# First product of a two-stack transformer kernel: weight block 0 split in halves, seven input chunks on another queue, one wait for each operand

## The chip, the core and the metric

The kernel runs on one core of one Trainium2 chip. A core has a matmul engine (TensorE, PE, with its weight loads shown as PEld), VectorE (DVE), ScalarE (ACT), GpSimd (POOL) and SyncE (SP), each with its own queue of instructions, and 16 DMA engines that they share. The metric is the device time of one execution in microseconds; the kernel before has a median of 3343.8 us over three runs (3342.38 to 3344.1). Lower is better.

## The reference, cut to what matters

```python
def reference(x, norm_g, w_in, w_out, ...):        # x (1, 1024, 1024), float32
    x = first_block(x, ...)                        # two hybrid layers, a final rmsnorm
    return second_block(x, ...)                    # two layers of attention and FFN

def hybrid_layer(x, norm_g, w_in, ...):
    h = rmsnorm(x, norm_g)                         # x * rsqrt(mean(x * x) + eps) * norm_g
    proj = jnp.einsum("bsd,de->bse", h, w_in)      # this document is about its first columns
    ...
```

## The kernel before

Activations lie transposed: eight chunks of 128 features by 1024 positions (`xt`). The weights come as a stream of blocks of 128 x 1024; block n holds, for 128 output features, the weights of all eight input chunks. "Product n" is the matrix product with block n.

A product is made in three parts, for precision. The input is split into a rounded part and a rest (`in_hi`, `in_lo`), and so is the weight block (`w_hi`, `w_lo`). Per chunk PE does three pairs of matmuls (L954), a pair covering 2 x 512 positions: w_hi with in_hi, w_hi with in_lo, w_lo with in_hi. A product is 8 chunks x 3 = 24 pairs.

Who makes what, at the start of the program:

- SyncE loads weight blocks 0 and 1 into the two slots of `w_raw` (L616). It issues block 1 only when input chunk 3 has landed, and block 2 when block 0 is split.
- ScalarE's queue issues the parameters (L1603) and all eight input chunks (L1605), then loads its function table, and makes `in_hi` of each chunk as it lands (L1455), scaled by the first norm's gains. After that it makes the squares of the eight chunks (L1461), the first into SBUF, the others into PSUM.
- GpSimd rounds weight block 0 into `w_hi` in one operation (L869), later block 1 into `w_hi` and `w_lo` (L873, L876). From block 2 on it works in halves of 512 (L751, L754).
- VectorE makes `w_lo` of block 0 (L2283), then the eight `in_lo` (L2038), then adds up the squares in seven additions (L2048), each for the running sum in SBUF and one square in PSUM.
- PE begins product 0 when the weight block is fully split, and begins each chunk when its `in_lo` is there (`before_chunk`). After nine pairs of product 1 it makes the row sums of the squares (L1003), 16 small matmuls, for which it waits for VectorE's last addition (`acc_ready`). From them VectorE makes the factor of the norm; PE spreads it (L1020) after 21 pairs of product 1, ScalarE copies it into `rfac` (L1487), and with it VectorE takes the products out of PSUM (L2013).

The order of the work is written out by hand, engine by engine, and semaphores tie the engines together: `hi_ready` and `lo_ready` count the input parts, `w_split` the weight blocks that are split, `pool_own` GpSimd's own operations, `taken` the products that VectorE has taken out.

Of the kernel before, what the change touches and what calls it, by code (L numbers as in the profile page):

```python
# [29 lines left out]
F32 = mybir.dt.float32  # L30
# [5 lines left out]
P = 128  # L36
# [242 lines left out]
def build(nc, x_in, w_in, w_ffn, par_in, lam_in, rpb_in, c_ident, c_rope, c_gqa, c_na, c_ret, c_alibi, out):  # L279
    ctx = ExitStack()  # L280
    with ctx:
# [188 lines left out]
        pool_scaled = signal("pool_scaled")  # L470
        out_ready = signal("out_ready")
        out_sem = signal("out_sem")
        dve_own = ctx.enter_context(nc.semaphore("dve_own"))
        dve_step = ctx.enter_context(nc.semaphore("dve_step"))
        pool_own = ctx.enter_context(nc.semaphore("pool_own"))
# [131 lines left out]
        def _(sp):  # L607
            def load(pair, first):
                for j in range(2):
                    if first and j:  # L610

                        sp.wait_ge(x_in_sem[3].handle, 16)
                    if not first:

                        sp.wait_ge(w_split.handle, pair * 2 + (j - 1))
                    sp.dma_start(w_raw[:, j, :], w_in[bass.ds(pair * 2 + j, 1), :, :].rearrange("a p n -> (a p) n")  # L616
                                 ).then_inc(raw_in[j].handle, 16)
# [98 lines left out]
        def _(pool):  # L716
# [131 lines left out]
            def rest_of_down(l, p, i):  # L848
# [11 lines left out]
                else:  # L860
# [5 lines left out]
            pool.wait_ge(pool_own, 1)  # L866

            pool.wait_ge(raw_in[0].handle, 16)
            pool.tensor_tensor(w_hi[:, 0, :], w_raw[:, 0, :], ones[:, 0:1].broadcast_to([P, KC * P]),  # L869
                               ALU.mult).then_inc(pool_own, 2)  # L870
            pool.wait_ge(w_split.handle, 1)
            pool.wait_ge(raw_in[1].handle, 16)
            pool.tensor_tensor(w_hi[:, 1, :], w_raw[:, 1, :], ones[:, 0:1].broadcast_to([P, KC * P]),  # L873
# [48 lines left out]
        @block.tensor  # L922
        def _(pe):
            def product(stack, l, n, hi, lo, chunks=KC, k0=0, before_chunk=None, between=(), after_output=False,
                        read=None, reads=(), ready=(), free=None, bank=None, order=None):

                if isinstance(n, tuple):
                    n, j = n  # L930
                    w_index, w_slot, w_k = n - (KC if after_output else 0), j, 0
                else:
                    j = n % 2
                    w_index, w_slot, w_k = weights_of(stack, n)

                if not ready:
                    pe.wait_ge(w_split.handle, w_split.at(stack, l, w_index + 1))

                pe.wait_ge(taken.handle, taken.at(stack, l, n - 1 if free is None else free))
                i, at = 0, [(2 * b + 1) * 3 * chunks // max(1, len(between)) // 2 for b in range(len(between))]  # L940
                for turn, k in enumerate(order or range(chunks)):
                    if before_chunk:
                        before_chunk(turn)
                    for chunk, split, count in ready:
                        if chunk == k:
                            pe.wait_ge(split.handle, split.at(stack, l, count))
                    for w, parts in ((w_hi, (hi, lo)), (w_lo, (hi,))):
                        for part in parts:
                            for b, work in zip(at, between):
                                if b == i and work:  # L950
                                    work()
                            i += 1
                            for h in range(2):
                                last = pe.matmul(ps[:, (2 * j if bank is None else bank) + h, :], w[:, w_slot, (w_k + k) * P:(w_k + k + 1) * P],  # L954
                                                 part[:, k0 + k, h * HALF:(h + 1) * HALF],
                                                 start=(turn == 0 and w is w_hi and part is hi),
                                                 stop=(turn == chunks - 1 and w is w_lo))
                    if k in reads:
                        last.then_inc(read.handle, 1)
                last.then_inc(done.handle, 1)  # L960
# [237 lines left out]

            for l in range(DEPTH):
                block_of = lambda n, **k: product(0, l, n, in_hi, in_lo, **k)  # L1200

                def evacuated(n):
                    pe.wait_ge(taken.handle, taken.at(0, l, n))

                block_of(0, before_chunk=chunk_wait(0, l, -8))

                def sums():
                    pe.wait_ge(acc_ready.handle, acc_ready.at(0, l, 0))
                    row_sums(st[:, ACC, :])

                if l:
                    sums()
                block_of(1, between=[None, None if l else sums, None, lambda: spread(diag_ready.at(0, l, 1), to=(4, 5))])

                if l:
                    pe.wait_ge(acc_x_ready.handle, acc_x_ready.at(0, l, 0))
                block_of(2, free=0, bank=6)
                block_of(3)
                for n in (4, 5, 6):
                    block_of(n)  # L1220
                evacuated(4)
                turn_values(0, l, 0, st[:, 8, :])
                block_of(7)

                pe.wait_ge(vt_taken.handle, vt_taken.at(0, l, 2))
                steps = attention(0, l, "gqa", 0, 0, 0,
                                  lambda t, kt: st[:, 18, kt * P + HD * (t % 2):kt * P + HD * (t % 2 + 1)], HD)
                block_of(8)
                for n in range(9, 19):
                    block_of(n, between=share("gqa", steps, n - 9))  # L1230
                for n in range(19, 23):
                    block_of(n)

                pe.wait_ge(conv_ready.handle, conv_ready.at(0, l, 1))
                for h in range(2):
                    for c in range(2):
                        last = pe.matmul(ps[:, 4 + h, :], ones[:, :], st[:, 12 + c, h * HALF:(h + 1) * HALF],
                                         start=(c == 0), stop=(c == 1))
                last.then_inc(mean_ready.handle, 1)
                block_of(23)  # L1240
                block_of(24)

                pe.wait_ge(lnsq_sum.handle, lnsq_sum.at(0, l, 1))
                row_sums(st[:, 14, :])

                pe.wait_ge(mixed_out.handle, mixed_out.at(0, l, NB))
                block_of(25, between=[None, lambda: spread(diag_ready.at(0, l, 2), DIAG_LN)])
                block_of(26)
                pe.wait_ge(fac_ready.handle, fac_ready.at(0, l, 2))
                block_of(27, between=[None, lambda: evacuated(27), lambda: turn_values(0, l, 2, st[:, 8, :])],  # L1250
                         read=first_read, reads=(3,))

                def turn_last_values():
                    evacuated(28)
                    turn_values(0, l, 4, st[:, 9, :])

                wait = chunk_wait(0, l, 0)
                block_of(28, chunks=4, before_chunk=wait)
                block_of(29, chunks=4, between=[turn_last_values])
                pe.wait_ge(vt_taken.handle, vt_taken.at(0, l, 6))  # L1260
                steps = attention(0, l, "na", ag["pieces"], ag["groups"], NB,
                                  lambda t, kt: st[:, 21 + kt // 4, (kt % 4) * 256 + t * HD:(kt % 4) * 256 + (t + 1) * HD],
                                  HD)
                for n in range(30, 35):
                    block_of(n, chunks=4, between=share("na", steps, n - 30))
                block_of(35, chunks=4)

                block_of(36, chunks=4, k0=4, before_chunk=chunk_wait(0, l, 4))
                for n in range(37, 44):
                    block_of(n, chunks=4, k0=4, read=tail_read, reads=range(3) if n == 43 else ())  # L1270
# [179 lines left out]
        def _(act):  # L1450
# [150 lines left out]
                return [lambda u=u: step(u) for u in range(STEPS)]  # L1601

            act.dma_start(par[:, 0:NPAR], par_in).then_inc(par_in_sem.handle, 16)  # L1603
            for c in range(KC):
                act.dma_start(xt[:, c, :], x_in[c, :, :]).then_inc(x_in_sem[c].handle, 16)  # L1605

            act.wait_ge(pool_own, 1)
            act.activation(small[:, 96:97], ones[:, 0:1], ACT.Exp)
# [387 lines left out]
        def _(dve):  # L1996
# [154 lines left out]
            def attention(stack, l, kind, p0, g0, r0, bias, finish):  # L2151
# [87 lines left out]
                def step(u):  # L2239
# [34 lines left out]
                    if kind == "gqa" and u % 4 == 3 and u < len(units):  # L2274
# [4 lines left out]


            dve.engine_nop().then_inc(taken.handle, 2)
            dve.wait_ge(pool_own, 3)
            dve.tensor_tensor(w_lo[:, 0, :], w_raw[:, 0, :], w_hi[:, 0, :].bitcast(F32), ALU.subtract  # L2283
                              ).then_inc(w_split.handle, 1)
            for c in range(KC):
                split_lo(0, 0, -8, lambda c: xt[:, c, :], lambda c: par[:, O_FIRST + c:O_FIRST + c + 1], chunks=[c])
            for c in range(1, KC):
                sum_squares(c + 1, c, bank=4 + 2 * (c % 2))
            dve.wait_ge(const_in.handle, 16)
# [739 lines left out]
```

## Time and profile before

| | before |
|---|---|
| median of three runs | 3343.8 us |
| the profiled execution | 3344.28 us |
| its span, first to last instruction | 3342.4 us |
| mean granted clock of TensorE in it | 0.994 |
| busy: PE, PEld, VectorE, ScalarE, GpSimd | 98%, 80%, 64%, 34%, 45% |

The times come from runs without the profiler, the span from one profiled execution. A busy share is an average over 3342 us; the change lies in the first 40 us, which are 1.2% of the span, so it is the waits and the order of time of that stretch that tell about it, and the shares don't. In the order of time neighbours of one kind are put together with their count; an idle time stands in brackets with the instruction that ended it. GpSimd's spans are rough.

### The profile page before, as it was taken

To read this page: it belongs to the slowest core of one execution; us is meant where nothing else is said; L and a number is where in the kernel's file an instruction comes from. 1 tells how busy PE (TensorE), PEld (TensorE's weight loads), DVE (VectorE), ACT (ScalarE), POOL (GpSimd) and SP (SyncE) were. 2 spreads that over 40 slices of the span, in tenths; PEclk is the share of its full clock that TensorE was granted. 3 is DMA by queue.
4 is the path that set the end of the run, shared out by engine and by line. 5 is a ranking of instruction groups with operands and counts; after the bars stand their busy time and mean duration, and the time that the engine had idled before them with its cause. 6 is when DMAs were issued, how large, how long until landed. Compare 5 with 4: busy or idle time off the path is not lost. (4 is left out here: it accounts for less than half of the span.)

```text
span 3342.4 us, 43883 instructions
## 1 busy us (share of the span) xinstructions
PE 3271.5 (98%) x17076; PEld 2680.6 (80%) x17076; DVE 2132.6 (64%) x3009; ACT 1149.6 (34%) x2094; POOL 1503.2 (45%) x967
## 2 busy tenths in 40 slices
PE   8999999999999999999999999999999999999997
PEld 7778778878778888777888888889887778888886
DVE  5777645777647233878667685631458776676656
ACT  2230352130353001565333344510027543333454
POOL 4535324535414433326565554443332375655443
PEclk9999999999999999999999999999999999999998
DMA  4112103112101111103223354311120122223642
GB/s 159 39 34 86 60 20 92 47 33 81 66 14 45 57 39 39 51 9 119 103 95 109 109 217 164 117 44 58 32 70 7 66 99 107 101 99 127 238 155 88
DMA packets 98883, 275.17 MB, mean 82 GB/s; under 512 B 22912, under 2 KB 23296, under 8 KB 89216
## 3 DMA queue, kind: packets, MB, share of 16 engines
q1 hardware_dynamic: 76448, 241.20, 20.7%
q10 hardware_dynamic: 22240, 31.27, 2.9%
q8 instruction: 135, 2.21, 0.3%
q14 instruction: 60, 0.49, 0.1%
HBM read 214.24 MB, written 58.98 MB: 82 GB/s over the span
## 5 line engine op out<-in xcount | busy, mean ns | idle before, releaser
L1433 PE MATMUL ps<-sl_r,sl_r 128*128 128x512 f32 x5544 | 1265.9, 390 | 6.4 <-DVE sl_r L2667 3.4
L1433 PEld LDWEIGHTS ps<-sl_r,sl_r 128*128 128x128 f32 x5544 | 1041.9, 188 | 229.1 <-DVE sl_r L2667 5.0
L751 POOL TENSOR_TENSOR w_hi<-w_raw,ones_r 128x512 fp32r<-128x512 f32 x220 | 282.4, 1284 | 860.9 <-PE ps L954 844.6
L954 PE MATMUL ps<-in_hi,w_hi 128*128 128x512 f32 x1920 | 613.8, 401 | 15.6 <-DVE in_lo L2038 10.0
L954 PE MATMUL ps<-in_hi,w_lo 128*128 128x512 f32 x1920 | 598.7, 393 | 0.0
L954 PE MATMUL ps<-in_lo,w_hi 128*128 128x512 f32 x1920 | 598.0, 393 | 0.0
L954 PEld LDWEIGHTS ps<-in_hi,w_hi 128*128 128x128 f32 x1920 | 347.9, 189 | 102.5 <-issue 34.8
L954 PEld LDWEIGHTS ps<-in_lo,w_hi 128*128 128x128 f32 x1920 | 358.8, 188 | 76.4 <-issue 1.4
L954 PEld LDWEIGHTS ps<-in_hi,w_lo 128*128 128x128 f32 x1920 | 357.6, 188 | 75.2 <-issue 1.4
L844 POOL TENSOR_TENSOR sl_r<-sl,sl_r 128x1024 fp32r<-128x1024 f32 x92 | 249.3, 2722 | 313.0 <-ACT sl_r L1811 300.2
L754 POOL TENSOR_TENSOR w_lo<-w_raw,w_hi 128x512 fp32r<-128x512 f32 x220 | 337.0, 1532 | 17.3
L2679 DVE TENSOR_TENSOR sl_r<-raw_pair,sl_r 128x1024 fp32r<-128x1024 f32 x88 | 211.9, 2446 | 157.2 <-ACT sl_r L1811 157.2
L2013 DVE TENSOR_TENSOR st<-ps,rfac 128x1024 f32<-128x1024 f32 x88 | 107.4, 1223 | 248.3 <-PE ps L954 228.8
L1827 ACT ACTIVATE ps<-ps 128x512 f32<-128x512 f32 x204 | 118.7, 582 | 355.9 <-PE ps L1433 355.8
L819 POOL TENSOR_TENSOR sl<-raw_pair 128x1024 f32<-128x1024 f32 (+1 forms) x68 | 175.4, 2580 | 103.8 <-DVE sl_r L2741 73.0
L1556 ACT ACTIVATE st<-ps 128x384 f32<-128x384 f32 (+3 forms) x256 | 122.9, 480 | 257.5 <-PE ps L1115 257.4
L2354 DVE SCALAR_TENSOR_TENSOR st<-st,cur 128x1023 f32<-128x1023 f32 (+14 forms) x128 | 190.2, 1486 | 2.0
L1811 ACT ACTIVATE sl_r<-sl 128x1024 fp32r<-128x1024 f32 (+1 forms) x136 | 139.5, 1027 | 50.0 <-POOL sl L819 21.5
L1735 ACT ACTIVATE mask_gqa<-ps 128x128 bf16<-128x128 f32 x64 | 16.8, 278 | 403.4 <-PE ps L1343 379.2
L988 PE MATMUL ps<-w_hi,in_hi 128*128 128x256 f32 x512 | 146.1, 285 | 1.1 <-DVE st L2013 1.1
L988 PE MATMUL ps<-w_hi,in_lo 128*128 128x256 f32 x512 | 144.9, 283 | 0.0
L988 PE MATMUL ps<-w_lo,in_hi 128*128 128x256 f32 x512 | 144.8, 283 | 0.0
(247 smaller groups left out, 4328.8 us busy)
## 6 DMA issues: line engine op xcount, KB each, us to landing
w_raw<-w_in SPq DMA_DIRECT2D x136, 512.0 KB, 3.3
raw_pair<-w_ffn SPq DMA_DIRECT2D x68, 1024.0 KB, 5.4
sl<-op_kept SPq DMA_DIRECT2D x70, 512.0 KB, 5.1
op_kept<-sl SPq DMA_DIRECT2D x44, 512.0 KB, 2.9
op_kept<-st SPq DMA_DIRECT2D x22, 512.0 KB, 2.7
x_put_away<-xt SPq DMA_DIRECT2D x16, 512.0 KB, 7.8
xt<-x_put_away SPq DMA_DIRECT2D x16, 512.0 KB, 10.1
op_kept<-st SPq DMA_DIRECT2D x22, 256.0 KB, 2.0
```

The costliest lines, as they stand in the source:

```text
L751: pool.tensor_tensor(w_hi[:, j, cols], w_raw[:, j, cols], ones[:, 0:1].broadcast_to([P, HALF]), ALU.mult).then_inc(pool_own, 1)
L754: rest = pool.tensor_tensor(w_lo[:, j, cols], w_raw[:, j, cols], w_hi[:, j, cols].bitcast(F32), ALU.subtract)
L819: pool.tensor_tensor(s13.rearrange("p (a n) -> p a n", a=2)[:, :, 0:w], a21[:, 0:w].unsqueeze(1).broadcast_to([P, 2, w]), raw[:, HALF:3 * ...
L844: pool.tensor_tensor(to, pair_sums(p)[i], sl_r[:, RING[p % 2][hi], :].bitcast(F32), ALU.subtract).then_inc(pair_sum_lo.handle, 1)
L954: last = pe.matmul(ps[:, (2 * j if bank is None else bank) + h, :], w[:, w_slot, (w_k + k) * P:(w_k + k + 1) * P], part[:, k0 + k, h * HAL ...
L988: last = pe.matmul(out, x[:, k, tokens], w[:, 0:2, k * P:(k + 1) * P], start=(k == 0 and b % 2 == 0 and x is in_hi and w is w_hi), stop=(k ...
L1433: last = pe.matmul(ps[:, to[name], :], ring(sl_r, p, wp[w])[:, k * P:(k + 1) * P], part, start=(name in ("P1", "P5") and k == 0 and wp is ...
L1556: act.activation(turned_buffer(kind, g)[:, 0:w], ps[:, 6, 0:w], ACT.Copy).then_inc(turned_out.handle, 1)
L1811: act.activation(to, source, ACT.Copy).then_inc(pair_hi.handle, 1)
L1827: act.activation(to, ps[:, of, :], ACT.Copy).then_inc(carried.handle, 1)
L2354: return dve.scalar_tensor_tensor(acc[:, a:b], source[:, a + d:b + d], weight, acc[:, a:b], ALU.mult, ALU.add)
L2679: dve.tensor_tensor(lo, source, hi.bitcast(F32), ALU.subtract).then_inc(pair_lo.handle, 1)
```

## The change

Four things are edited. (1) GpSimd rounds weight block 0 in two halves of 512 (chunks 0 to 3, chunks 4 to 7) and signals each. (2) VectorE makes `w_lo` of block 0 in two halves as well, behind `in_lo` of chunk 0 and behind `in_lo` of chunk 1; the first half has a semaphore of its own, `first_lo`. (3) ScalarE's queue issues the parameters and chunk 0 alone; SyncE's queue issues chunks 1 to 7 between weight block 0 and the wait for chunk 3. (4) In product 0 of the first layer PE no longer waits for the whole block and for each `in_lo` at the head of its chunk; it waits ahead of each pair of matmuls for what the pair reads: `in_hi` and the half of `w_hi`, then `in_lo`, then the half of `w_lo`. The second layer keeps the old waits.

```diff
@@ -470,6 +470,7 @@
         pool_scaled = signal("pool_scaled")
         out_ready = signal("out_ready")
         out_sem = signal("out_sem")
+        first_lo = ctx.enter_context(nc.semaphore("first_lo"))
         dve_own = ctx.enter_context(nc.semaphore("dve_own"))
         dve_step = ctx.enter_context(nc.semaphore("dve_step"))
         pool_own = ctx.enter_context(nc.semaphore("pool_own"))
@@ -608,6 +609,8 @@
             def load(pair, first):
                 for j in range(2):
                     if first and j:
+                        for c in range(1, KC):
+                            sp.dma_start(xt[:, c, :], x_in[c, :, :]).then_inc(x_in_sem[c].handle, 16)
 
                         sp.wait_ge(x_in_sem[3].handle, 16)
                     if not first:
@@ -866,8 +869,10 @@
             pool.wait_ge(pool_own, 1)
 
             pool.wait_ge(raw_in[0].handle, 16)
-            pool.tensor_tensor(w_hi[:, 0, :], w_raw[:, 0, :], ones[:, 0:1].broadcast_to([P, KC * P]),
-                               ALU.mult).then_inc(pool_own, 2)
+            for h in range(2):
+                cols = slice(h * HALF, (h + 1) * HALF)
+                pool.tensor_tensor(w_hi[:, 0, cols], w_raw[:, 0, cols], ones[:, 0:1].broadcast_to([P, HALF]),
+                                   ALU.mult).then_inc(pool_own, 1)
             pool.wait_ge(w_split.handle, 1)
             pool.wait_ge(raw_in[1].handle, 16)
             pool.tensor_tensor(w_hi[:, 1, :], w_raw[:, 1, :], ones[:, 0:1].broadcast_to([P, KC * P]),
@@ -922,7 +927,7 @@
         @block.tensor
         def _(pe):
             def product(stack, l, n, hi, lo, chunks=KC, k0=0, before_chunk=None, between=(), after_output=False,
-                        read=None, reads=(), ready=(), free=None, bank=None, order=None):
+                        read=None, reads=(), ready=(), free=None, bank=None, order=None, split_waits=False):
 
 
 
@@ -933,7 +938,7 @@
                     j = n % 2
                     w_index, w_slot, w_k = weights_of(stack, n)
 
-                if not ready:
+                if not ready and not split_waits:
                     pe.wait_ge(w_split.handle, w_split.at(stack, l, w_index + 1))
 
                 pe.wait_ge(taken.handle, taken.at(stack, l, n - 1 if free is None else free))
@@ -1202,7 +1207,29 @@
                 def evacuated(n):
                     pe.wait_ge(taken.handle, taken.at(0, l, n))
 
-                block_of(0, before_chunk=chunk_wait(0, l, -8))
+                def first_rounded(k):
+
+                    if k % 4 == 0:
+                        pe.wait_ge(pool_own, k // 4 + 2)
+                    pe.wait_ge(hi_ready.handle, hi_ready.at(0, 0, k - 7))
+
+                def first_rest(k):
+
+                    pe.wait_ge(lo_ready.handle, lo_ready.at(0, 0, k - 7))
+
+                def first_weights_rest(k):
+
+                    if k == 0:
+                        pe.wait_ge(first_lo, 1)
+                    if k == 4:
+                        pe.wait_ge(w_split.handle, w_split.at(0, 0, 1))
+
+                if l:
+                    block_of(0, before_chunk=chunk_wait(0, l, -8))
+                else:
+                    block_of(0, split_waits=True,
+                             between=[lambda k=k, work=work: work(k) for k in range(KC)
+                                      for work in (first_rounded, first_rest, first_weights_rest)])
 
                 def sums():
                     pe.wait_ge(acc_ready.handle, acc_ready.at(0, l, 0))
@@ -1601,8 +1628,7 @@
                 return [lambda u=u: step(u) for u in range(STEPS)]
 
             act.dma_start(par[:, 0:NPAR], par_in).then_inc(par_in_sem.handle, 16)
-            for c in range(KC):
-                act.dma_start(xt[:, c, :], x_in[c, :, :]).then_inc(x_in_sem[c].handle, 16)
+            act.dma_start(xt[:, 0, :], x_in[0, :, :]).then_inc(x_in_sem[0].handle, 16)
 
             act.wait_ge(pool_own, 1)
             act.activation(small[:, 96:97], ones[:, 0:1], ACT.Exp)
@@ -2279,11 +2305,13 @@
 
 
             dve.engine_nop().then_inc(taken.handle, 2)
-            dve.wait_ge(pool_own, 3)
-            dve.tensor_tensor(w_lo[:, 0, :], w_raw[:, 0, :], w_hi[:, 0, :].bitcast(F32), ALU.subtract
-                              ).then_inc(w_split.handle, 1)
             for c in range(KC):
                 split_lo(0, 0, -8, lambda c: xt[:, c, :], lambda c: par[:, O_FIRST + c:O_FIRST + c + 1], chunks=[c])
+                if c < 2:
+                    cols = slice(c * HALF, (c + 1) * HALF)
+                    dve.wait_ge(pool_own, c + 2)
+                    dve.tensor_tensor(w_lo[:, 0, cols], w_raw[:, 0, cols], w_hi[:, 0, cols].bitcast(F32), ALU.subtract
+                                      ).then_inc((first_lo, w_split.handle)[c], 1)
             for c in range(1, KC):
                 sum_squares(c + 1, c, bank=4 + 2 * (c % 2))
             dve.wait_ge(const_in.handle, 16)
```

On VectorE, from the program's start: `w_lo` is the rest of the weight block, `in_lo` that of an input chunk, `st` the sum of squares. Before:

```order
L2283 TENSOR_TENSOR w_lo<-w_raw,w_hi 128x1024 [waits pool_own]
L2038 SCALAR_TENSOR_TENSOR in_lo<-xt,par,in_hi 128x1024 [waits hi_ready] x8
L2048 TENSOR_TENSOR st<-st,ps 128x1024 [waits squared]
L2048 TENSOR_TENSOR st<-st,ps 128x1024 [waits squared,dve_own] x6
```

After:

```order
L2064 SCALAR_TENSOR_TENSOR in_lo<-xt,par,in_hi 128x1024 [waits hi_ready]
L2313 TENSOR_TENSOR w_lo<-w_raw,w_hi 128x512 [waits pool_own]
L2064 SCALAR_TENSOR_TENSOR in_lo<-xt,par,in_hi 128x1024 [waits hi_ready]
L2313 TENSOR_TENSOR w_lo<-w_raw,w_hi 128x512 [waits pool_own]
L2064 SCALAR_TENSOR_TENSOR in_lo<-xt,par,in_hi 128x1024 [waits hi_ready] x6
L2074 TENSOR_TENSOR st<-st,ps 128x1024 [waits squared]
L2074 TENSOR_TENSOR st<-st,ps 128x1024 [waits squared,dve_own] x6
```

The operation on `w_lo` of 1024 has become two of 512, which stand behind the first and the second `in_lo`. Nothing else on VectorE has moved.

On PE, the first chunks of product 0. Before:

```order
L954 MATMUL ps<-in_hi,w_hi 128x512 [waits lo_ready,taken,w_split]
L954 MATMUL ps<-in_hi,w_hi 128x512
L954 MATMUL ps<-in_lo,w_hi 128x512 x2
L954 MATMUL ps<-in_hi,w_lo 128x512 x2
L954 MATMUL ps<-in_hi,w_hi 128x512 [waits lo_ready]
L954 MATMUL ps<-in_hi,w_hi 128x512
L954 MATMUL ps<-in_lo,w_hi 128x512 x2
L954 MATMUL ps<-in_hi,w_lo 128x512 x2
```

After:

```order
L959 MATMUL ps<-in_hi,w_hi 128x512 [waits hi_ready,pool_own,taken]
L959 MATMUL ps<-in_hi,w_hi 128x512
L959 MATMUL ps<-in_lo,w_hi 128x512 [waits lo_ready]
L959 MATMUL ps<-in_lo,w_hi 128x512
L959 MATMUL ps<-in_hi,w_lo 128x512 [waits first_lo]
L959 MATMUL ps<-in_hi,w_lo 128x512
L959 MATMUL ps<-in_hi,w_hi 128x512 [waits hi_ready]
L959 MATMUL ps<-in_hi,w_hi 128x512
L959 MATMUL ps<-in_lo,w_hi 128x512 [waits lo_ready]
L959 MATMUL ps<-in_lo,w_hi 128x512
L959 MATMUL ps<-in_hi,w_lo 128x512 x2
L959 MATMUL ps<-in_hi,w_hi 128x512 [waits hi_ready]
```

The matmuls stand in the same order. The wait at the head of a chunk was for `lo_ready` and has become one for `hi_ready`; waits for `lo_ready` and for the halves of the weight rest stand inside the chunk.

On SyncE, from the program's start. Before:

```order
L616 DMA w_raw<-w_in 128x1024
L616 DMA w_raw<-w_in 128x1024 [waits x_in3]
L660 UNCONDITIONAL_BRANCH
L660 ISA
L616 ISA [waits w_split]
```

After:

```order
L619 DMA w_raw<-w_in 128x1024
L613 DMA xt<-x_in 128x1024 x7
L619 DMA w_raw<-w_in 128x1024 [waits x_in3]
L663 UNCONDITIONAL_BRANCH
L663 ISA
L619 ISA [waits w_split]
L619 DMA w_raw<-w_in 128x1024
```

Seven transfers of input chunks stand between weight block 0 and the wait for chunk 3. On ScalarE's queue the issues of L1605 are one instead of eight, and nothing else has moved there.

## Rows read from the trace of the kernel before

**Rows 1.** The page's first part, PE: busy us (share of span) and instructions.

```profile
PE 3271.5 (98%) x17076; PEld 2680.6 (80%) x17076; DVE 2132.6 (64%) x3009; ACT 1149.6 (34%) x2094; POOL 1503.2 (45%) x967
```

**Rows 2.** Waits, 0 to 45 us: who waited for whom, us in total, times, longest.

```profile
PE ps L954 <- DVE in_lo L2038: 9.6, 1, 9.6
...
PE ps L1003 <- DVE st L2048: 2.0, 1, 2.0
...
ACT in_hi L1455 <- DMA xt<-x_in: 1.2, 1, 1.2
```

**Rows 3.** Order of time, from 0 us: start us, us, engine, line, operation, count.

```profile
1.18 4.26 ACTq L1605 DMA_DIRECT2D xt<-x_in  x8
...
5.15 1.89 POOL L869 TENSOR_TENSOR w_hi<-w_raw,ones_r 128x1024 fp32r<-128x1024 f32 x1 [4.05 <-DMA w_raw<-w_in]
...
5.48 1.28 ACT L1608 ACT_TABLE_LOAD   x1 [5.48 <-issue]
...
6.88 8.29 ACT L1455 ACTIVATE in_hi<-xt,par 128x1024 fp32r<-128x1024 f32 x7
...
7.07 1.23 DVE L2283 TENSOR_TENSOR w_lo<-w_raw,w_hi 128x1024 fp32r<-128x1024 f32 x1 [7.07 <-POOL w_hi L869]
...
8.21 8.46 DVE L2038 SCALAR_TENSOR_TENSOR in_lo<-xt,par,in_hi 128x1024 fp32r<-128x1024 f32 x7
...
11.48 1.05 PE L954 MATMUL ps<-in_hi,w_lo 128*128 128x512 f32 x2
...
12.34 0.92 PE L954 MATMUL ps<-in_hi,w_hi 128*128 128x512 f32 x2
...
16.73 1.90 POOL L873 TENSOR_TENSOR w_hi<-w_raw,ones_r 128x1024 fp32r<-128x1024 f32 x1 [9.70 <-DMA w_raw<-w_in]
...
17.59 2.11 DVE L2038 SCALAR_TENSOR_TENSOR in_lo<-xt,par,in_hi 128x1024 fp32r<-128x1024 f32 x1 [0.92 <-ACT in_hi L1455]
...
18.71 3.27 POOL L876 TENSOR_TENSOR w_lo<-w_raw,w_hi 128x1024 fp32r<-128x1024 f32 x1
...
19.63 8.74 DVE L2048 TENSOR_TENSOR st<-st,ps 128x1024 f32<-128x1024 f32 x7
...
28.43 2.14 PE L1003 MATMUL ps<-ones_r,st 128*128 128x1 f32 x16 [1.97 <-DVE st L2048]
```

**Rows 4.** Transfers of chunks 0, 1, 7 (last: us to landing); queues, 3 to 4 us; SyncE.

```profile
xt<-x_in ACTq DMA_DIRECT2D x1, 512.0 KB, 5.1
...
xt<-x_in ACTq DMA_DIRECT2D x1, 512.0 KB, 5.9
...
xt<-x_in ACTq DMA_DIRECT2D x1, 512.0 KB, 11.4
...
q1 hardware_dynamic: 74, 0.30, 73.5%
...
q10 hardware_dynamic: 67, 0.07, 19.7%
...
10.17 1.05 SPq L616 DMA_DIRECT2D w_raw<-w_in  x2
```

**Rows 5.** Order of time, 61 to 66 us, GpSimd and VectorE; source view of L797.

```profile
61.75 1.04 POOL L751 TENSOR_TENSOR w_hi<-w_raw,ones_r 128x512 fp32r<-128x512 f32 x1 [6.11 <-PE ps L954]
...
62.87 2.34 POOL L754 TENSOR_TENSOR w_lo<-w_raw,w_hi 128x512 fp32r<-128x512 f32 x1
...
64.10 2.19 DVE L2336 TENSOR_TENSOR st<-st 128x1024 f32<-128x1024 f32 x1
...
65.17 2.02 POOL L751 TENSOR_TENSOR w_hi<-w_raw,ones_r 128x512 fp32r<-128x512 f32 x1
...
L797 POOL TENSOR_TENSOR w_lo<-w_raw,w_hi x4: 2398/2403/2408, 1128.3 to 2420.7; 128x1024 fp32r<-128x1024 f32 x4
```

**Rows 6.** Windows, PE: stretch, us, busy (instructions), granted clock, DMA share, GB/s.

```profile
24.00:26.50 2.50, 2.45 (x11) 1.00 0.31 126
...
30.40:33.40 3.00, 3.00 (x8) 0.50 0.05 16
```

## The prediction, made before the changed kernel ran

> **What bounds the kernel now.** First the busy shares: the matmul engine (PE) is busy for 98% of the span [rows 1]. The change touches the first 40 us alone, so it can win or lose only what PE waits for there. Second the waits of the first 45 us [rows 2]: PE stands still for 9.6 us until the first rest of an input chunk (in_lo, VectorE) is made, and once more for 2.0 us, before the row sums of L1003, until VectorE has added the squares (L2048). Third the order of time [rows 3]: PE runs product 0 and nine pairs of matmuls of product 1, up to about 26.4, then waits 1.97 us to 28.43. So the start of product 0 is not what sets the time. What sets it is when VectorE ends its last addition of squares at 28.37 (19.63 + 8.74). Ahead of those seven additions stand on VectorE, in one line, w_lo (from 7.07) and the eight in_lo, seven of them from 8.21, one every 1.20 us ((8.46 - 1.28) / 6). The eighth starts late, at 17.59, because its chunk lands late (0.92 us of waiting for ScalarE there [rows 3], and ScalarE 1.2 us for the transfer [rows 2]), and takes 2.11 us in place of 1.28.
>
> Why 2.11: GpSimd's w_hi of weight block 1 runs until 18.63, and in_lo ends 1.07 us after that; GpSimd's w_lo, begun at 18.71, takes 3.27 us where the same shape otherwise takes 2.40 [rows 3, 5]. Further on [rows 5] the two engines go strictly in turns: VectorE's operation of 64.10 ends 1.08 us after GpSimd's of 62.87 has ended, and GpSimd's of 65.17 ends 0.91 us after VectorE's of 64.10. GpSimd gets its turn though VectorE's operations stand there with some 0.04 us between them. The additions of squares, which read PSUM, take no part: they keep to 1.25 us each while GpSimd works [rows 3].
>
> **The change part by part.** I follow VectorE's line to its new end.
>
> 1. ScalarE's queue issues two transfers in place of nine. Its table load can then start near 1.7 instead of 5.48, and in_hi of chunk 0, which started at 6.88 behind the table load and a small operation, waits for chunk 0 alone. Chunk 0 was issued at 1.18 and landed 5.1 us later, at 6.3 [rows 3, 4]. If that stays, the gain is 0.6 us.
>
> 2. The seven other chunks go to SyncE's queue, right behind weight block 0: seven issues of at most 0.53 us (two took 1.05 [rows 4]), done before 5; nothing else waits in that queue before 10.17. But chunk 1 is now in another queue than chunk 0 and can be served beside it. In the stretch from 3 to 4 us two queues hold work, and the packets are 74 of one and 67 of the other [rows 4], about one to one. Chunk 0 stands behind the parameters, which were still moving then. Chunks 0 and 1 together are done when chunk 1 was done before, at 7.6 (issued 0.5 us behind chunk 0, 5.9 us to its landing [rows 4]), since the bytes ahead are the same ones. So chunk 0 lands between 6.3 (nothing shared) and 7.6 (fully shared); I take 7.6, since one to one is the only sharing that the rows show this early. in_hi of chunk 0 then ends at 7.6 + 1.13 = 8.75, and in_lo of chunk 0 starts at 8.8 (7.5 at the early bound) instead of 8.21.
>
> The Trainium skill (DMA: Bandwidth & Descriptors, "Queues, rings and completion order") says that a DMA engine takes turns between the queues that hold work for it, a whole packet of descriptors at a time. If a packet is one transfer's share on an engine, that gives one of the two bounds above and nothing between them: chunk 0 goes either ahead of chunk 1 or behind it. The interleaved single packets between 3 and 4 us look finer than that.
>
> 3. Chunk 7 shared the end of its way with weight block 1 and landed at 5.0 + 11.4 = 16.4 (issued as the last of eight, 0.45 us before 5.44, the end of the issues [rows 3, 4]). In one queue it is ahead of block 1: from chunk 1 (7.6) and chunk 3 (which let block 1 be issued at 10.17 [rows 4]) a chunk takes 1.3 us, so chunk 7 lands at 15.4 and block 1 at 16.7. GpSimd's w_hi of block 1, which waited for the landing and started at 16.73 [rows 3], starts near 16.8. The lateness of chunk 7 is gone (1.0 us), but VectorE is no longer waiting for it; see 4.
>
> 4. w_lo of block 0 is cut in two, behind in_lo of chunks 0 and 1. Whole it occupied 1.14 us (7.07 to 8.21 [rows 3]); two halves I put at 1.2. They are the same work later in the line. VectorE stood idle before 7.07 and could fill that time with nothing, so a line that began with w_lo at 7.07 now begins at 8.8 with in_lo: in_lo of chunk k starts at 8.8 + 1.2 k + 1.2 for k of 2 and more. Chunk 5: 16.0 to 17.2.
>
> 5. What this runs into: w_hi of block 1 comes at 16.8, while in_lo of chunk 5 runs, and two in_lo are still to come; before, one was. By the turns of [rows 5]: w_hi runs from 17.2 for 1.77 us (1.90 less 0.13: a half block takes 1.04 alone and 0.91 after a wait) to 19.0; in_lo 6 runs 1.08 to 20.05; w_lo of block 1 takes 2.27 to 22.3 (before: 19.70 to 21.98, 2.28); in_lo 7 ends at 23.4, against 19.70. Seven additions from 23.3: 32.05. The row sums start at 32.1 instead of 28.43: **3.7 us later**.
>
> 6. PE's waits by operand. The first pair of matmuls starts at 8.8 instead of 9.6, by in_hi and half of w_hi, and the pair with w_lo needs the half of about 10.7. Product 0 ends two pairs after the last in_lo: 23.4 + 2 x 0.45 = 24.3 (a pair at full clock: 11 matmuls in 2.45 us [rows 6]). Block 1 is split at 22.3, so product 1 goes on at once; nine pairs bring PE to 28.4, or to 32.0 at the lower clock, where a pair takes 0.86 (11.48 to 12.34 [rows 3]). Both lie before 32.1. So the earlier start is worth nothing, and the new standstills in product 0 (about 3 us for in_lo 6 and 7) lie beside work that was waited for anyway. Behind a waiting matmul stand only matmuls of the same product; GpSimd waits for the end of product 0 to split block 2, which nobody needs before product 2.
>
> 7. w_hi in halves on GpSimd: 2 x 1.04 instead of 1.89 [rows 3, 5], 0.2 us more, ending near 7.2, beside the wait for chunk 0. Nothing. If in_hi came early, the second half is still needed only for VectorE's second w_lo, after 9.
>
> 8. After the row sums PE came back at the lower clock: 0.50 from 30.4 to 33.4 [rows 6]. It stood still for 2.0 us ahead of them [rows 2]; now it does so for up to 3.7. I take the same cost at the return.
>
> The later chain (row factor, spread, evacuation) starts from the row sums and moves with them; PE is busy throughout afterwards, so 3.7 us reach the end. The sum goes against the profiled execution, 3344.28 us with a span of 3342.4: 3348.0. The median of the three runs is 0.5 us under it: **3347.5 us**, 0.1% slower. Two runs of this kernel differ by 1.7 us and a measurement hardly tells less than 0.2% (6.7 us) from no change; the forecast is thus "no difference that can be told".
>
> **The rivals.**
>
> A. VectorE and GpSimd collide once, as before. This happens if chunk 0 lands before about 7.1, or if block 1 lands after 17.1, so that in_lo 6 is already running. Then w_hi follows in_lo 6, and in_lo 7 follows w_hi: with chunk 0 at 6.3 in_lo 7 ends at 17.1 + 1.77 + 1.08 = 19.95 (+0.3); with chunk 0 at 7.6 and a late block 1 at 18.4 + 1.77 + 1.08 = 21.25 (+1.6). About +0.9: 3344.7. For it: the order of issue (chunk 0 at 1.18) may favour it. Against it: one to one packets.
>
> B. A gain. VectorE keeps its turn for operations in a row, or block 1 comes so late that all in_lo are through. Then in_lo 7 ends at 18.4 to 19.7, which is 1.3 us to nothing before 19.70: 3342.5 to 3343.8. Against it speak the turns of [rows 5]. More than this there is not: chunk 7 must land, and 8 in_lo and 2 halves must pass.
>
> C. The other side, slower by more than 0.2%: the fed-by-drops PE never gets the full clock in product 0. All pairs then take 0.86: 24 of them end at 8.8 + 20.6 = 29.4, nine more at 37.1, and the row sums start at 37.1 instead of 28.43, 8.7 us later: 3352.5. It decides if the clock has not risen by about 20, when PE would overtake the 32.1 of VectorE. Against it: at 0.86 a chunk takes 2.6 us of PE, twice the 1.2 of an in_lo, so PE is busy without a gap until it is fast; before, the pair of 12.34 was already quicker than the one ahead of it (0.92 against 1.05 us [rows 3]).
>
> D. The change doesn't do what it says: PE starts product 0 no earlier, since chunk 0 lands at 7.6. That is within the forecast, and costs nothing by itself.
>
> **How the numbers follow.** Forecast (two turns lost) 0.58, A 0.23, B 0.13, C 0.06. The forecast's own range is 3346 to 3349 (the additions may end 0.8 us either way, and runs differ by 0.9). The range with A and most of B: 3342.7 to 3349.3; outside it lie C and the edges, under 2 in 10. Slower by over 0.2% (above 3350.5): C and a little, 0.07. Faster by over 0.2% (below 3337.1): no case reaches it, 0.02 for what I don't see. Within: 0.91.
>
> **What would show it.** In the new trace: the table load before 2; chunk 0's in_hi starting near 7.6 (forecast) or 6.3 (A); in_lo of chunk 5 running when w_hi of block 1 starts; two in_lo of 2.2 us and more, w_lo of block 1 ending past 22; the last addition ending at 32; PE's second standstill there ending at 32.1. If the last addition ends by 28.4, the step that failed is 5, or the landing of chunk 0 in 2. A wait of PE ahead of product 1 would refute 6.

## The result

The changed kernel takes 3349.39 us (median of 20 executions), the kernel before, run beside it, 3343.39 us: ratio 1.0019, 95% interval 1.0012 to 1.0025. It is 6.0 us slower. One of the changed kernel's 20 executions, 3638.89 us at a granted clock of 0.846, is a slow one and is left out of the ratio. The forecast was 3347.5 with a range to 3349.3, from a base of 3343.8. The sign and the lost turns hold, the size doesn't: 3.7 us were forecast and 6.0 came, 0.1 us outside the range.

Busy shares of the changed kernel, beside [rows 1]:

```profile
PE 3274.0 (98%) x17076; PEld 2680.4 (80%) x17076; DVE 2133.9 (64%) x3010; ACT 1149.6 (34%) x2094; POOL 1506.9 (45%) x968
```

The shares are the same as before and explain nothing. The waits of the first 45 us do, beside [rows 2] (who waited for whom: us in total, times, longest):

```profile
PE ps L959 <- ACT in_hi L1482: 9.2, 1, 9.2
...
ACT in_hi L1482 <- DMA xt<-x_in: 4.7, 1, 4.7
...
PE ps L1008 <- DVE st L2074: 3.4, 1, 3.4
...
PE ps L959 <- DVE in_lo L2064: 2.1, 2, 1.7
```

PE starts 0.4 us earlier, and pays with 2.1 us inside product 0 and 3.4 instead of 2.0 us ahead of the row sums. The order of time of the same stretch, beside [rows 3]:

```profile
1.18 0.45 ACTq L1631 DMA_DIRECT2D xt<-x_in  x1
...
1.66 1.28 ACT L1634 ACT_TABLE_LOAD   x1 [1.66 <-PEq L3051]
...
7.90 7.39 ACT L1482 ACTIVATE in_hi<-xt,par 128x1024 fp32r<-128x1024 f32 x7 [4.74 <-DMA xt<-x_in]
...
9.08 1.28 DVE L2064 SCALAR_TENSOR_TENSOR in_lo<-xt,par,in_hi 128x1024 fp32r<-128x1024 f32 x1 [9.08 <-ACT in_hi L1482]
...
16.27 4.11 DVE L2064 SCALAR_TENSOR_TENSOR in_lo<-xt,par,in_hi 128x1024 fp32r<-128x1024 f32 x2
...
16.61 2.69 POOL L878 TENSOR_TENSOR w_hi<-w_raw,ones_r 128x1024 fp32r<-128x1024 f32 x1 [9.80 <-DMA w_raw<-w_in]
...
19.38 3.24 POOL L881 TENSOR_TENSOR w_lo<-w_raw,w_hi 128x1024 fp32r<-128x1024 f32 x1
...
20.30 3.40 DVE L2064 SCALAR_TENSOR_TENSOR in_lo<-xt,par,in_hi 128x1024 fp32r<-128x1024 f32 x1
...
23.63 8.73 DVE L2074 TENSOR_TENSOR st<-st,ps 128x1024 f32<-128x1024 f32 x7
...
32.42 2.76 PE L1008 MATMUL ps<-ones_r,st 128*128 128x1 f32 x16 [3.38 <-DVE st L2074]
```

Chunk 0 landed at 7.8 (6.3 before), so the line of in_lo starts at 9.08. w_hi of block 1 comes at 16.61, inside in_lo 5 (16.27 to 17.55), and waits for it. Then the turns: w_hi to 19.30, in_lo 6 to 20.38, w_lo to 22.62, in_lo 7 to 23.70. The last addition ends at 32.36, 4.0 us later than at 28.37.

The last 2 us stand after it. PE's order of time at the spread of the row factor, first the kernel before, then the changed one:

```profile
37.41 1.07 PE L1020 MATMUL ps<-st_r,ones_r 128*128 128x512 f32 x4
```

```profile
42.99 1.07 PE L1025 MATMUL ps<-st_r,ones_r 128*128 128x512 f32 x4
```

Windows of PE in the same order (stretch, us, busy, granted clock, DMA share, GB/s):

```profile
30.00:33.50 3.50, 3.50 (x11) 0.51 0.14 55
33.50:37.00 3.50, 3.50 (x17) 1.00 0.00 0
37.00:40.20 3.20, 3.20 (x16) 1.00 0.30 120
28.00:45.00 17.00, 16.57 (x74) 0.90 0.46 145
```

```profile
30.00:33.50 3.50, 1.08 (x9) 0.98 0.71 241
33.50:37.00 3.50, 3.50 (x13) 0.50 0.12 45
37.00:40.20 3.20, 3.20 (x9) 0.51 0.00 0
28.00:45.00 17.00, 13.62 (x54) 0.80 0.17 59
```

A granted clock of 0.50 is 1.2 GHz, one of 1.00 is 2.4 GHz. The mean over the 17 us from 28 to 45 gives the time at 1.2 GHz: 0.90 is 3.4 us of it, 0.80 is 6.8 us. So PE ran about twice as long at 1.2 GHz after its standstill as before. The row sums take 2.76 instead of 2.14 us, and PE gets to the spread 5.6 us later than before (42.99 against 37.41), not 4.0.

Both traces keep this distance for over 1,000 us. Then it shrinks, behind row sums near 1,555 us that the change doesn't touch (the kernel before, then the changed one; row sums, then windows):

```profile
1555.21 3.01 PE L1003 MATMUL ps<-ones_r,st 128*128 128x1 f32 x16 [1.49 <-DVE st L2048]
...
1540.00:1580.00 40.00, 36.54 (x152) 0.91 0.28 99
```

```profile
1560.91 2.10 PE L1008 MATMUL ps<-ones_r,st 128*128 128x1 f32 x16 [1.48 <-DVE st L2074]
...
1540.00:1580.00 40.00, 37.06 (x159) 0.96 0.36 132
```

The same instructions with the same standstill (1.49 and 1.48 us) were followed by 6.8 us at 1.2 GHz in one trace and by 3.4 us in the other (40 us at a mean of 0.91 and of 0.96). The distance is 5.7 us at these row sums and 4.1 at the spread behind them (1568.47 and 1572.56), which is why the two profiled executions end 4.9 us apart and not 6.0. Two executions of one program differ like this too: in the changed kernel with the row sums later, profiled twice further down, the clock from 1040 to 1080 us was 0.91 and 0.96. So the length of such a stretch isn't fixed by the instructions.

### The profile page after: what moved, and what is told of

Its sections match the earlier page's. It is cut to its first block and busy times, and to the rows that moved or that the text cites. A ratio compares the mean times of both kernels' runs of the same rounds, so it can differ in the third digit from the quotient of the medians.

```text
span 3347.3 us, 43886 instructions
## 1 busy us (share of the span) xinstructions
PE 3274.0 (98%) x17076; PEld 2680.4 (80%) x17076; DVE 2133.9 (64%) x3010; ACT 1149.6 (34%) x2094; POOL 1506.9 (45%) x968
## 5 line engine op out<-in xcount | busy, mean ns | idle before, releaser
L1761 ACT ACTIVATE mask_gqa<-ps 128x128 bf16<-128x128 f32 x64 | 16.8, 278 | 403.6 <-PE ps L1370 379.4
```

## The experiments

Each but the last two was timed over 11 executions, beside runs of the kernel before of 3343.58 us (the first four) or 3343.69 us (the next four).

**One part at a time.** The queue alone, on the kernel before (cut to what matters):

```diff
-            for c in range(KC):
-                act.dma_start(xt[:, c, :], ...)
+            act.dma_start(xt[:, 0, :], ...)       # chunks 1 to 7: SyncE, behind weight block 0
```

> The kernel before with one edit of the change: input chunks 1 to 7 issued by SyncE's queue. Theory T (turns of VectorE and GpSimd, plus a longer lower clock after a longer standstill of PE): w_lo of block 0 is whole and ahead of the in_lo, made while chunk 0 (landing near 7.8) is awaited, so the line of in_lo starts at 9.08 and in_lo 6 runs from 16.3 to 17.5; w_hi of block 1, coming at 16.6, then stands between in_lo 6 and in_lo 7 only. One turn lost: in_lo 7 ends near 20.4, the last addition near 29.1, 0.7 us later than before; median 3344 to 3345. Rival Q (the queue alone makes the loss, by the late chunk 0): in_lo 7 ends at 23 and the median is 3348 or more.

Measured: 3343.43 us, ratio 1.0001 (0.9992 to 1.0010). The trace, VectorE and GpSimd:

```profile
8.93 11.30 DVE L2039 SCALAR_TENSOR_TENSOR in_lo<-xt,par,in_hi 128x1024 fp32r<-128x1024 f32 x8 [0.96 <-ACT in_hi L1457]
16.46 2.69 POOL L875 TENSOR_TENSOR w_hi<-w_raw,ones_r 128x1024 fp32r<-128x1024 f32 x1 [9.75 <-DMA w_raw<-w_in]
...
20.16 8.74 DVE L2049 TENSOR_TENSOR st<-st,ps 128x1024 f32<-128x1024 f32 x7
```

The windows of PE:

```profile
33.50:37.00 3.50, 3.50 (x10) 0.50 0.00 0
28.00:45.00 17.00, 16.05 (x65) 0.80 0.35 117
```

PE stood still for 1.98 us ahead of the row sums, as in the kernel before, and yet ran for 6.8 us at 1.2 GHz. This profiled execution is the slowest of the eleven (3345.61 us). So the double stretch doesn't need the longer standstill; see below.

Then the changed kernel with the queue undone (all eight chunks on ScalarE's queue again, the halves and the waits kept):

> The changed kernel with all input chunks back on ScalarE's queue; the halves and the waits by operand stay. Theory T: chunk 0 lands at 6.3, in_hi starts at 6.88 behind the table load, in_lo 0 at 8.05, in_lo 6 from 16.4 to 17.6, one turn lost: in_lo 7 ends near 20.4, last addition near 29.1, 0.7 us later than before; median 3344 to 3345. Rival H (cutting w_lo and the new order make the loss whatever the queue): in_lo 7 ends past 22.5, median 3347 or more.

Measured: 3344.04 us, ratio 1.0001 (0.9990 to 1.0011). Here too w_hi takes 2.70 us, one in_lo stands behind it, and the additions run from 20.15 for 8.74 us. In both, the last addition ends at 28.9, where 29.1 was expected: one turn lost, as in the kernel before (28.37). Neither half of the change costs anything that can be told; only together do they move two in_lo behind weight block 1. Q and H fall.

**The collision taken away.** The changed kernel with one wait more:

```diff
             pool.wait_ge(raw_in[1].handle, 16)
+            pool.wait_ge(lo_ready.handle, lo_ready.at(0, 0, 0))      # all eight in_lo
             pool.tensor_tensor(w_hi[:, 1, :], ...)
```

> The changed kernel with one wait added: GpSimd starts w_hi of weight block 1 only when all eight in_lo are done. Theory T: every in_lo takes 1.28 us, in_lo 7 ends near 20.0 instead of 23.7, last addition near 28.7 instead of 32.36. Block 1 is split near 24.4 and PE, done with product 0 near 21, waits for it; nine pairs end at 28.5 to 32, so the row sums start at 28.7 to 32. Median 3344 to 3346, against 3349.4 of the changed kernel. Rival (the in_lo are slow for another reason than GpSimd's turns, for instance the late chunk 7): they stay at 2.2 us and more, and the median stays at 3349.

Measured: 3343.52 us, ratio 0.9999 (0.9990 to 1.0008), 5.9 us below the changed kernel. The trace, the six last in_lo, the additions and the row sums:

```profile
12.62 7.25 DVE L2065 SCALAR_TENSOR_TENSOR in_lo<-xt,par,in_hi 128x1024 fp32r<-128x1024 f32 x6
19.79 8.74 DVE L2075 TENSOR_TENSOR st<-st,ps 128x1024 f32<-128x1024 f32 x7
...
28.66 1.88 PE L1009 MATMUL ps<-ones_r,st 128*128 128x1 f32 x16
```

Six in_lo take 7.25 us where they took 11.03 (12.68 to 23.71). The price was paid elsewhere: PE waited 1.7 us for the split of block 1, and came to the row sums at 28.66, after the last addition (28.53), without a standstill there. Its clock stayed at 2.4 GHz (1.00 from 28 to 45). So without the two turns the whole loss is gone, but this run takes away the late addition and the standstill together and can't price them apart.

**A late addition by itself.** The kernel before, with three additions to an unused slot ahead of the last one:

```diff
             for c in range(1, KC):
+                if c == KC - 1:
+                    for i in range(3):
+                        link(dve.tensor_tensor(st[:, 7, :], st[:, ACC, :], flat(ps, 4, 2), ALU.add))
                 sum_squares(c + 1, c, bank=4 + 2 * (c % 2))
```

> The kernel before with three idle additions (to an unused slot) on VectorE ahead of the last one: the last addition ends near 32.2, 3.8 us later, and nothing else is touched. Theory T (the whole loss of the change comes by the late last addition: itself, and the half clock that a longer standstill of PE brings): standstill of PE near 5.8 us, two stretches at half clock, median 3349 to 3350, like the changed kernel's. Rival S (the late addition gives 3.8 us and the rest of the change's 6.0 comes from something else in it): 3347.4.

Measured: 3349.71 us, ratio 1.0020 (1.0011 to 1.0029): 6.0 us above the kernel before, the loss of the whole change. The last additions, and PE:

```profile
30.89 1.22 DVE L2048 TENSOR_TENSOR st<-st,ps 128x1024 f32<-128x1024 f32 x1
...
32.17 3.57 PE L1003 MATMUL ps<-ones_r,st 128*128 128x1 f32 x16 [4.77 <-DVE st L2048]
```

```profile
30.00:33.50 3.50, 1.33 (x7) 0.80 0.29 114
33.50:37.00 3.50, 3.50 (x14) 0.50 0.02 5
37.00:40.20 3.20, 3.20 (x11) 0.70 0.00 0
28.00:45.00 17.00, 12.83 (x50) 0.80 0.15 50
```

PE stood still for 4.8 us, where 5.8 was expected. An addition that ends 3.7 us late (32.11) costs 6.0 us. The row sums themselves (3.57 us) and the pairs after them run at the lower clock, for 6.8 us in all. Rival S falls: nothing else in the change is needed for the 2 us on top.

**The standstill filled.** The changed kernel with seven pairs more ahead of the wait; they overwrite product 0, whose values are lost, so this kernel tells about the time alone:

```diff
                 def sums():
+                    if not l:
+                        for k in range(7):
+                            for h in range(2):
+                                pe.matmul(ps[:, h, :], w_hi[:, 1, ...], in_hi[:, k, ...], start=(k == 0), stop=(k == 6))
                     pe.wait_ge(acc_ready.handle, acc_ready.at(0, l, 0))
```

> The changed kernel with seven more pairs of matmuls (into product 0's banks, whose content is then wrong) ahead of the wait for the last addition, where PE stands still for 3.4 us. The last addition, at 32.36, isn't touched. Theory T (the standstill of 3.4 us brings a second stretch at half the clock, 1.6 to 2 us beyond the 4.0 us of the late addition): the granted clock is full after the row sums, which take about 2.1 us instead of 2.8, and both half-clock stretches go: median 2.5 to 3.5 us below the changed kernel, 3346 to 3347. Rival P (the stretch at half clock comes by where the stretches fall, not by the standstill): clock and time stay as they are, 3349.

Measured: 3348.04 us, ratio 1.0015 (1.0006 to 1.0024), 1.35 us below the changed kernel, less than the 2.5 to 3.5 expected. PE:

```profile
32.19 1.95 PE L1008 MATMUL ps<-ones_r,st 128*128 128x1 f32 x16 [0.21 <-DVE st L2079]
```

```profile
30.00:33.50 3.50, 3.29 (x21) 1.00 0.69 225
33.50:37.00 3.50, 3.50 (x16) 0.77 0.16 61
37.00:40.20 3.20, 3.20 (x11) 0.72 0.00 0
```

The row sums run at full clock, and the time at 1.2 GHz is 3.4 us, half of the changed kernel's; it still follows, after a standstill of only 0.2 us. Theory T was wrong that the standstill alone brings it. Half the stretch went with the standstill, which fits T, but one profile can't tell that from the difference between executions seen above by itself; the 1.35 us between the medians speak for it. Its own last addition also ended 0.2 us earlier (32.13).

**PE's waits alone.** The kernel before, with the waits for in_hi and in_lo ahead of the pairs that read them:

> The kernel before with one edit: in product 0 PE waits for in_hi ahead of the first pair of a chunk and for in_lo ahead of the second, in place of for in_lo at the chunk's head. Theory T: PE starts near 8.4 instead of 9.6 and reaches the row sums no later than before, and waits there for the last addition at 28.4 all the same: 3343 to 3344, no difference. Rival W (an earlier start is worth its 1.2 us): 3342.3.

Measured: 3344.15 us, ratio 1.0002 (0.9993 to 1.0011). PE starts at 8.2 instead of 9.6 and stands 1.7 us ahead of the row sums:

```profile
PE ps L954 <- DVE w_lo L2293: 8.2, 1, 8.2
PE ps L1003 <- DVE st L2058: 1.7, 1, 1.7
```

An earlier start of product 0 is worth nothing.

**The row sums later.** The kernel before, and the changed kernel, with the row sums after 19 pairs of product 1 and the spread inside product 2:

```diff
-                block_of(1, between=[None, None if l else sums, None, lambda: spread(...)])
+                to_spread = lambda: spread(diag_ready.at(0, l, 1), to=(4, 5))
+                block_of(1, between=[None, None, None, to_spread] if l else [None] * 6 + [sums, None])
...
-                block_of(2, free=0, bank=6)
+                block_of(2, free=0, bank=6, between=() if l else [None, to_spread, None, None])
```

> The kernel before with the row sums after 19 pairs of product 1 in place of 9, and the spread of the factor after 9 pairs of product 2 in place of 21 of product 1 (first layer only). The last addition stays at 28.4. Theory T: PE reaches the row sums near 31, so its standstill of 2.0 us goes, and with it, if the standstill is what brings the lower clock, the 1.6 us lost at half the clock; 3341.5 if the standstill alone goes, 3340 if the clock stays up as well. Rival R (the 16 small matmuls of the row sums bring the half-clock stretch by themselves): the stretch is still there after the row sums, 3341.5 to 3342.

> The changed kernel with the same later row sums and spread. The last addition stays at 32.4. Theory T: PE reaches the row sums near 33.5 without the standstill of 3.4 us, so a late last addition costs nothing; what is left against the same edit on the kernel before is the end of product 0, 24.8 against 22.2, 2.6 us. Expected 3342.5 to 3344, 5 to 7 us below the changed kernel. Rival (the loss is in product 0's own waits): 3347 and more.

Measured: on the kernel before 3340.22 us, ratio 0.9990 (0.9981 to 0.9999), 3.5 us faster than before and 9.2 us faster than the changed kernel; on the changed kernel 3343.31 us, ratio 0.9999 (0.9990 to 1.0008), 6.1 us below it. The first one's row sums and windows:

```profile
30.63 1.84 PE L1003 MATMUL ps<-ones_r,st 128*128 128x1 f32 x16
```

```profile
30.00:33.50 3.50, 3.50 (x25) 1.00 0.07 25
33.50:37.00 3.50, 3.50 (x17) 1.00 0.00 0
```

No standstill and no lower clock: rival R falls for this kernel. The new place changes what runs before and after the row sums as well, so the gain can't be put down to the standstill alone. The version with the later row sums on the kernel before is the fastest here.

**Who gets the turn.** In the second one's trace w_hi of block 1 started at the same time as in the changed kernel, and yet VectorE kept its turn twice, for in_lo 6 and 7:

```profile
12.68 7.26 DVE L2065 SCALAR_TENSOR_TENSOR in_lo<-xt,par,in_hi 128x1024 fp32r<-128x1024 f32 x6
16.61 5.09 POOL L878 TENSOR_TENSOR w_hi<-w_raw,ones_r 128x1024 fp32r<-128x1024 f32 x1 [9.56 <-DMA w_raw<-w_in]
```

GpSimd's w_hi waited from 16.61 until in_lo 7 was done (19.94). Both kernels ran once more, unedited.

> The changed kernel once more, for its order of time. In the profile of the changed kernel with later row sums GpSimd's w_hi of block 1 waited behind three in_lo (16.61 to 21.70), though it started at the same 16.61 as in the changed kernel, where it came between in_lo 5 and 6. Theory K (who gets the next turn is fixed by the program and its timing): again two turns lost, in_lo 6 and 7 of 2.9 and 3.4 us, last addition near 32.4. Rival X (it is drawn anew in each execution): now and then in_lo 6 and 7 of 1.28 us and a last addition near 28.6, and a time near 3345.

> The changed kernel with later row sums once more, for its order of time. Theory K: again w_hi of block 1 of 5.1 us and a last addition near 28.6. Rival X: two turns lost as in the changed kernel, last addition near 32.4. The time stays near 3343.3 in either, since product 1 starts at 24.2 (waiting for block 1's split) or 24.8 (end of product 0).

Measured: 3349.03 and 3341.88 us, one execution each, beside 3342.03. The changed kernel lost two turns again (w_hi 2.85 us, the additions from 23.87). The other, the same program that had kept them, lost them this time:

```profile
16.39 2.69 POOL L878 TENSOR_TENSOR w_hi<-w_raw,ones_r 128x1024 fp32r<-128x1024 f32 x1 [9.57 <-DMA w_raw<-w_in]
```

So theory K falls: the same program gives either order, with w_hi coming 0.3 us into in_lo 5 both times. Of the five profiles of the changed head (these four and that of the filled wait) one kept VectorE's turns; in the queue alone and the queue undone, where w_hi stood behind in_lo 6, it came ahead of in_lo 7 both times. In the changed kernel's own times no such execution shows; the quickest took 3347.68 us, where about 3343.5 would be expected (an estimate from the run with the collision taken away).

## Why the prediction was right and wrong

1. The table load starts early: right (1.66).
2. Chunk 0 shared its way with chunk 1: right, 7.8 against 7.6; the line of in_lo starts at 9.08 against 8.8.
3. Chunk 7 is ahead of block 1: ScalarE took it up at 15.19, w_hi of block 1 came at 16.61 (16.8 forecast). Right.
4 and 5. The turns: right in every end. in_lo 6 ended at 20.38 (20.05), w_lo at 22.62 (22.3), in_lo 7 at 23.70 (23.4), the last addition at 32.36 (32.05). All are 0.3 late by the start of the line. This term was 3.7 and measured 4.0. The queue alone and the halves alone confirm the count of turns, the added wait its price. Rival B's mechanism exists, against what I said of strict turns, but one profile in five had it.
6. PE's early start is worth nothing: right (3344.15 by itself, and no wait ahead of product 1; it stood 2.1 us inside product 0, I said about 3). The start itself came at 9.2 and not at 8.8, by the same 0.3 us of chunk 0 and 0.1 more.
7. Nothing, as forecast.
8. **This step failed.** "I take the same cost at the return": the extra time at the lower clock after the row sums was put at zero and is worth about 2.0 us (6.0 less 4.0 by the medians; 1.6 us in the profiles up to the spread). The changed kernel ran for 6.8 us at 1.2 GHz there and the kernel before for 3.4. The late addition alone, with nothing else changed, brings the same 6.8 us and costs the same 6.0 us. My price was read from one execution, a single row of 0.50 from 30.4 to 33.4, and took the return to be fixed. The row sums stood in the term as if they took 2.1 us at any clock; they took 2.76 and 3.57 when it had fallen.

What decides the length of the stretch stays open. The three profiles with a standstill of 3.4 us and more all had 6.8 us. Of the four with about 2 us (the kernel before, the queue alone, the queue undone, PE's waits alone) three had 3.4 us, and the queue alone had 6.8 us. So the later addition made the double stretch the rule, while at the old standstill it came in one profile of four; seven profiles are too few for a rate.

The range was too narrow above by 0.1 us for that reason: it held chance and the early bounds of chunk 0, and nothing for the clock between the forecast and rival C, where a whole product at the lower clock was priced. I was also wrong that under 0.2% can hardly be told from no change: the interval of 1.0012 to 1.0025 tells 0.19%.

## What to carry to other kernels

Before moving work earlier, find the wait that ends last and ask what the move does to it; here PE's start wasn't it, and VectorE's operations that take turns with GpSimd's were pushed into GpSimd's way. A later release can cost PE more than its lateness, 6.0 us for 3.7 here, because a longer time at the lower clock came with it. The one edit that gained time was neither an earlier operand nor another queue, but a place further back in PE's order for the small matmuls that wait. And a clock stretch read from one trace is one draw: read it in several before pricing it.

## What the runs showed of the hardware

- VectorE's in_lo and GpSimd's splits of weight block 1, which all read SBUF, block each other whole: in_lo took 1.28 us alone, 2.91 behind w_hi and 3.40 behind w_lo. The Trainium skill (SBUF — State Buffer, "Who interferes with whom") says that a VectorE instruction with two SBUF inputs contends with a GpSimd instruction that reads SBUF; of VectorE's two-port modes it says that whoever issues first holds the shared ports for the whole instruction. The durations agree with a whole-instruction block. The order doesn't always: once w_hi, which started at 16.61 by the trace, let two in_lo of 17.46 and 18.66 go ahead. What decides it stays open.
- Additions that read one operand from PSUM followed each other every 1.25 us (8.74 us for seven) with GpSimd busy or not.
- Two transfers from two queues, issued at the same time (1.18), landed 0.6 us apart, at 7.2 for SyncE's, behind weight block 0, and at 7.8 for ScalarE's, behind the parameters.
- The granted clock fell to 1.2 GHz at the row sums or after them in all seven profiles with a standstill of 1.7 to 4.8 us ahead of them, for 3.4 or 6.8 us. It stayed at 2.4 GHz without a standstill in the late row sums on either kernel and with the collision taken away, but fell in the filled wait, after a standstill of 0.2 us, 1.3 us behind the row sums. Whether the small matmuls do that by themselves, and when, was not settled.
